# Decoder layer on one core: four slots for the early weight units, the compression layer spread over four column groups, and one projection job moved behind the first scores

### Which function is being tuned?

```python
def reference(x, mem, ...):
    h = rmsnorm(x, g_mix[l])
    q_nsa, kv_nsa, gate_nsa, p_rwkv, q_mem, merge_logits = _split(h @ w_in[l], IN_SPLITS)
    o_a = nsa_mixer(q_nsa, kv_nsa, gate_nsa, ...)   # cmp_pe, cmp_w1, cmp_b1, cmp_w2: the compression network
    o_b = rwkv7_mixer(p_rwkv, rwkv_shift_mix[l], ...)
    o_m = memory_mixer(q_mem, rmsnorm(mem, g_mem[l]), mem_w_kv[l], ...)
    branches = jnp.einsum('nbsc,ncd->bsnd', jnp.stack([o_a, o_b, o_m], axis=0), w_branch[l])
    gates = jax.nn.sigmoid((merge_logits + b_merge[l])...)
    x = x + jnp.sum(gates * branches, axis=2) @ w_out[l]
    x = x + moe_ffn(rmsnorm(x, g_ffn[l]), router_w[l], router_b[l], exp_w1[l], ...)
```

### Which lines change?

- The first eight weight units use four slots; the two new ones lie at the top of the on-chip memory, where nothing else lives yet. From the ninth unit on there are two slots as before.
- The first compression layer turns its operands round: the 32 columns of `R` (one of them zero) are held in the array, and 128 columns of weights go through. The product for (j, l) goes to one of four groups of 32 output partitions, by j and by l even or odd, in one bank (`hacc`). VectorE copies the bank, and one more product with a 0/1 matrix (`pick`) adds the even and odd parts and turns the result back (`hid`). It stands behind `shift 0`.
- `shift 12` moves from ahead of `cT` to between the first two scores jobs and the first `turn`. `cT` moves from ahead of `qkT` to behind `memT`.
- Three fills of `pat` and `dE` move from VectorE to GpSimd.
- For the last two units of attention the half projection job stands ahead of `values` instead of behind it.

```diff
--- before.py
+++ after.py
@@ -47,7 +47,7 @@
 GN_EPS = 64e-5
 EM05 = float(np.exp(-0.5))
 UNIT = 4096
-N1 = 2
+N1, EARLY_N1 = 2, 4
 UNITS2 = 6
 W2_AT = 4
 TWICE = (0, 1, 2, 3)
...
@@ -90,6 +90,7 @@
     put("upp", (ci < cj) * 1.0)
     put("uppi", (ci <= cj) * 1.0)
     put("eye", (ci == cj) * 1.0)
+    put("pick", (i // CH == cj // 32) * (i % 32 == cj % 32) * (cj % 32 < 31) * 1.0)
     put("heads", (i // DH == j // DH) * 1.0)
     put("before", (i < j) * 1.0)
     put("ones", np.ones((P, P)))
...
@@ -150,7 +151,7 @@
 def attention_jobs():
-    jobs = [("scores", 0), ("scores", 1)]
+    jobs = [("scores", 0), ("scores", 1), ("shift", 12)]
     for u in range(len(UNITS)):
         jobs += [("turn", u)] + ([("scores", u + 2)] if u + 2 < len(UNITS) else [])
         jobs.append(("values", u))
...
@@ -182,9 +183,9 @@
         + [("mT", q, t) for t in range(TT) for q in range(2)] + [("kc", t) for t in range(TT)]
         + [(w, t) for w in ("vg", "qm") for t in range(TT)] + [("kcT",)]
         + [(w, t) for w in ("km", "vm") for t in range(TT)]
-        + [("hid",), ("shift", 0), ("shift", 2), ("cmp2",), ("shift", 12), ("cT",)]
+        + [("hacc",), ("shift", 0), ("hid",), ("shift", 2), ("cmp2",)]
         + [("qkT", t, q) for t in range(TT) for q in range(3)]
-        + [("memT", w, t) for w in "qk" for t in range(TT)]
+        + [("memT", w, t) for w in "qk" for t in range(TT)] + [("cT",)]
         + attention_jobs()
         + [("vtok", t) for t in range(TT)]
         + [("tok", "k", t) for t in range(TT)] + [("ta", hh) for hh in range(2)] + [("tok", "b", t) for t in range(TT)]
...
@@ -205,7 +206,7 @@
 LATE_BANK = {("out", 0, 0): 0, ("out", 0, 1): 1, ("out", 1, 0): 2, ("out", 1, 1): 3, ("h2T", 0, 0): 4,
              ("h2T", 1, 0): 5, ("logits", 0): 6, ("h2T", 0, 1): 7, ("h2T", 1, 1): 4, ("logits", 1): 6,
              ("rank",): 7, ("count",): 5, ("gateT",): 4}
-LATE_BANK |= {job: 5 for job in FILL}
+LATE_BANK |= {job: 5 for job in [("shift", 12)] + FILL}
 for _u in range(len(UNITS)):
     LATE_BANK |= {("turn", _u): 0, ("scores", _u): 1 + _u % 2, ("values", _u): 3 + _u % 2}
 for _q in range(2):
...
@@ -227,6 +228,15 @@
             + [f"merge{n}" for n in range(6)] + [f"branch{n}" for n in BRANCHES] + ["out0", "out1"])
 W1_AT = {name: n for n, name in enumerate(W1_UNITS)}
+
+W1_SLOT = dict(zip(W1_UNITS, (0, 1, 2, 3, 0, 1, 2, 3)))
+W1_SLOT |= {name: n % N1 for n, name in enumerate(W1_UNITS[8:-2])}
+W1_USE, W1_BEFORE = {}, {}
+for _n, _name in enumerate(W1_UNITS[:-2]):
+    _same = [w for w in W1_UNITS[:_n] if W1_SLOT[w] == W1_SLOT[_name]]
+    W1_USE[_name] = len(_same)
+    W1_BEFORE[_name] = _same[-1] if _same else None
+
 SEMS = """mem_in const_in tables_in small_in out_in late_in x_out
  v_step s_step xsq_done xr_done xn_done pp_done wa_done xg_done
  qk_sq qk_ss qk_r qk_rot R_zero tanh_in tanh_out ge_done kc_sq kc_r kc_rot
...
@@ -353,7 +363,7 @@
         qk = A.take(TT, 12, DH)
         kcv = A.take(TT, 2, P)
         qm, km = A.take(TT, MH, MD), A.take(TT, MH, MD)
-        R = A.take(2, 16, 31)
+        R = A.take(2, 16, 32)
         kn0 = A.take(DH, parts=NC)
         late_at = A.at
         vg = A.take(TT, 280)
...
@@ -365,6 +375,7 @@
         rs, rr = A.take(24), A.take(24)
         rsm, rrm = A.take(16), A.take(16)
         gates = A.take(TT, NH * 3)
+        hacc = arena.tensor[:, A.at + 2:A.at + 2 + P]
         hbias, hx, hu, ge = A.take(2), A.take(2, 30), A.take(2, 30), A.take(2, 30)
         ctok, csq, crot = A.take(2, 2, DH, parts=NC), A.take(2, DH, parts=NC), A.take(2, DH, parts=NC)
         cs2, cr2 = A.take(2, parts=NC), A.take(2, parts=NC)
...
@@ -373,6 +384,7 @@
         shared = A.at
         rot1, rot2 = A.take(TT, 12, DH), A.take(TT, 12, DH)
         sqx = rot1.rearrange("p a b c -> p (a b c)")[:, 0:D]
+        w1_slots = slots + [arena.tensor[:, arena_size - n * UNIT:arena_size - (n - 1) * UNIT] for n in (2, 1)]
         A.at = shared
         sb_s, sb_e, sb_eT = A.take(2, 512), A.take(2, 512), A.take(2, 512)
         mx, nmx, sm, fac = A.take(2, 4), A.take(2, 4), A.take(2, 4), A.take(2, 4)
...
@@ -512,9 +524,9 @@
                     sp.dma_start(b1_sb.rearrange("p a b -> p (a b)"), ins["exp_b1"]).then_inc(s["late_in"], 16)
                     taken(sp, ("var", 1))
                     load(0, 0, 0)
-                if n >= N1:
-                    filled(sp, last[W1_UNITS[n - N1]])
-                sp.dma_start(slots[n % N1], ins["weights"][n]).then_inc(unit_in[n % N1], 16)
+                if W1_BEFORE[name]:
+                    filled(sp, last[W1_BEFORE[name]])
+                sp.dma_start(w1_slots[W1_SLOT[name]], ins["weights"][n]).then_inc(unit_in[W1_SLOT[name]], 16)
                 if n == 0:
                     sp.dma_start(const[:, EARLY:], ins["const"][:, EARLY:]).then_inc(s["tables_in"], 16)
                     sp.dma_start(ms, ins["mem"].rearrange(rows, p=P)).then_inc(s["mem_in"], 16)
...
@@ -610,6 +622,11 @@
             inv_sqrt(s["qk_ss"], 1, rr, rs, 24, s["qk_r"])
             inv_sqrt(s["qm_sq"], 1, rrm, rsm, 16, s["qm_r"])
             inv_sqrt(s["kc_sq"], 1, cr2, cs2, 2, s["kc_r"], NC)
+            taken(eng, ("cT",))
+            eng.memset(pat, 1.0).then_inc(s["pat_set"], 1)
+            eng.wait_ge(s["pat_set"], 1)
+            eng.memset(pat.rearrange("p (a b) -> p a b", a=16)[:, :, 0:1], 0.0).then_inc(s["pat_zero"], 1)
+            eng.memset(dE[:, :, 0:1], 0.0).then_inc(s["pat_zero"], 1)
             for t in range(TT):
                 b, used = BANK[("out", t, 1)]
                 inv_sqrt(bank_free[b], used + 1, rstd[:, 4 + t:5 + t], stat[:, 6 + t:7 + t], 1, s["x1_r"])
...
@@ -692,6 +709,7 @@
                 do(tt(qk[:, t], rot1[:, t], rot2[:, t], ALU.add), s["qk_rot"])
             do(cp(R[:, :, :, 30], pe_sb))
+            do(eng.memset(R[:, :, :, 31:32], 0.0))
             full(("kcT",))
             src = B(("kcT",)).rearrange("p (j c l two) -> p j two l c", j=2, c=16, two=2)
             n = 0
...
@@ -719,6 +737,8 @@
                 do(tt(f, f, bc(rrm[:, 8 * i:8 * i + 8], 2, MD), ALU.mult), s["qm_n"])
+            full(("hacc",))
+            free(cp(hacc, B(("hacc",))[:, 0:P]), ("hacc",))
             full(("hid",))
             hid = B(("hid",))[:, 0:64].rearrange("p (j c) -> p j c", j=2)
             do(tt(hbias, hid[:, :, 30], V("cmp_b1"), ALU.add))
...
@@ -834,10 +854,6 @@
                     shift_mix(0)
                 if u == 2:
                     shift_mix(2)
-                    do(eng.memset(pat, 1.0))
-                    settle()
-                    do(eng.memset(pat.rearrange("p (a b) -> p a b", a=16)[:, :, 0:1], 0.0))
-                    do(eng.memset(dE[:, :, 0:1], 0.0))
                 if u == 3:
                     shift_mix(4)
                     eng.wait_ge(s["wa_done"], 2)
...
@@ -850,6 +866,8 @@
                     shift_mix(8)
                     eng.wait_ge(s["decay_done"], 2)
                     settle()
+                    eng.wait_ge(s["pat_set"], 1)
+                    eng.wait_ge(s["pat_zero"], 2)
                     flat = dE.rearrange("p a b -> p (a b)")
                     do(eng.tensor_tensor_scan(flat, pat, flat, 0.0, ALU.mult, ALU.add), s["sums_done"])
                 if u == 8:
...
@@ -1191,14 +1209,13 @@
             eng.wait_ge(s["tanh_in"], 1)
             do(act_(hu, hu, ACT.Tanh, scale=0.7978845608028654), s["tanh_out"])
             shift(2)
-            shift(12)
-            full(("cT",))
-            free(cp(kcT, B(("cT",), DH)[:, 0:2 * NC].rearrange("p (g c) -> p g c", g=2)), ("cT",))
             for t in range(TT):
                 for q in range(3):
                     full(("qkT", t, q))
                     free(cp(qkT[:, 4 * q:4 * q + 4, t * P:(t + 1) * P],
                             B(("qkT", t, q), DH).rearrange("p (h n) -> p h n", h=4)), ("qkT", t, q))
+            full(("cT",))
+            free(cp(kcT, B(("cT",), DH)[:, 0:2 * NC].rearrange("p (g c) -> p g c", g=2)), ("cT",))
             def filler(u):
                 kind, ct = FILL[FILL_UNITS.index(u) // 2]
...
@@ -1250,6 +1267,7 @@
             exps(0)
             exps(1)
+            shift(12)
             for u in range(len(UNITS)):
                 full(("turn", u))
                 if u >= 2:
...
@@ -1363,9 +1381,8 @@
                 ins_.then_inc(bank_full[BANK[job][0]], 1)
             def weights(name):
-                n = W1_AT[name]
-                pe.wait_ge(unit_in[n % N1], 16 * (n // N1 + 1))
-                return slots[n % N1]
+                pe.wait_ge(unit_in[W1_SLOT[name]], 16 * (W1_USE[name] + 1))
+                return w1_slots[W1_SLOT[name]]
             def mm(o, lhsT, rhs, start=True, stop=True):
                 return pe.matmul(o, lhsT, rhs, start=start, stop=stop, skip_group_check=True)
...
@@ -1450,15 +1467,21 @@
                     taken(pe, ("mT", q, t))
             token_rows("km")
             token_rows("vm")
-            use(("hid",))
+            use(("hacc",))
```

(50 more changed lines are left out.)

### Where does the old version spend its time?

How to read it: one execution, slowest core, us unless ns; L and a number is a source line. 1 busy time by engine, 2 the same in 40 slices (tenths; PEclk the granted TensorE clock), 3 DMA queues, 4 the chain that set the end, 5 groups by cost and what they waited for, 6 DMA issues and landing times.

```text
span 1376.5 us, 18843 instructions
## 1 busy us (share of the span) xinstructions
PE 1290.4 (94%) x7744; PEld 652.5 (47%) x7744; DVE 402.2 (29%) x972; ACT 167.6 (12%) x394; POOL 13.3 (1%) x13
## 2 busy tenths in 40 slices
PE   6999999989999999998999998899988999999897
PEld 3558788777885443432434333233332334434332
DVE  4322566521362222221222122122221222222212
ACT  0002244332101000000000000000000000000000
POOL 0200000000000000000000000000000000000000
PEclk9998899999999899999999999999999999999999
DMA  7444121302568899999999999999999999999996
GB/s 291 152 175 183 49 75 62 111 16 71 215 250 343 369 366 427 428 428 427 427 428 427 428 427 428 428 428 428 427 427 428 428 427 428 428 428 427 427 427 272
DMA packets 33640, 456.22 MB, mean 331 GB/s; under 512 B 4126, under 2 KB 4510, under 8 KB 6206
## 3 DMA queue, kind: packets, MB, share of 16 engines
q1 hardware_dynamic: 33598, 455.61, 79.4%
HBM read 454.54 MB, written 1.05 MB: 331 GB/s over the span
## 4 chain that ended last, share of the span: by engine, by line
PE 69%; DMA 27%; DVE 2%; issue 1%; ACT 0%; SPq 0%; POOL 0%; DVEq 0%; POOLq 0%
PE banks L1371 66%; DMA arena<-experts 26%; PE banks L1374 3%; DVE arena L1071 1%; DMA arena<-weights 1%; DMA arena<-x 0%; DVE arena L757 0%; SPq L503 0%; ACT arena L1283 0%; ACT arena L1214 0%; DVE arena L634 0%; ACT arena L1258 0%; DVE arena L625 0%; DVE arena L837 0%; DVE arena L663 0%
## 5 line engine op out<-in xcount | busy, mean ns | idle before, releaser
L1371 PE MATMUL banks<-arena 128*64 128x512 f32 (+8 forms) x7208 | 1224.3, 442 | 64.9 <-DMA arena<-experts 44.1
L1371 PEld LDWEIGHTS banks<-arena 128*64 128x64 f32 (+4 forms) x7208 | 594.1, 155 | 630.5 <-issue 600.0
L1142 DVE COPY arena<-banks 128x512 f32<-128x512 f32 x32 | 22.1, 691 | 367.6 <-PE banks L1371 367.6
L1108 DVE TENSOR_TENSOR arena<-banks,arena 128x512 f32<-128x512 f32 x64 | 44.1, 689 | 213.2 <-PE banks L1374 213.2
L1374 PEld LDWEIGHTS banks<-arena 128*128 128x128 f32 (+3 forms) x536 | 60.0, 140 | 86.5 <-issue 83.2
L1374 PE MATMUL banks<-arena 128*128 128x128 f32 (+3 forms) x536 | 86.3, 287 | 14.9 <-DVE arena L647 10.9
L1348 ACT ACTIVATE arena<-arena 128x256 f32<-128x256 f32 x64 | 26.6, 416 | 575.6 <-DVE arena L1112 575.6
L1346 ACT COPY arena<-banks 128x512 f32<-128x512 f32 x64 | 37.5, 585 | 268.3 <-PE banks L1371 268.3
L1071 DVE TENSOR_TENSOR arena<-banks,arena 128x512 f32<-128x512 f32 x32 | 22.1, 692 | 97.8 <-PE banks L1371 97.8
L1116 DVE SCALAR_TENSOR_TENSOR arena<-arena 128x256 f32<-128x256 f32 x64 | 27.3, 426 | 17.9 <-ACT arena L1348 17.9
L1119 DVE SCALAR_TENSOR_TENSOR arena<-arena 128x256 f32<-128x256 f32 x64 | 27.3, 426 | 2.2
(11 more groups left out here) (166 smaller groups left out, 247.6 us busy)
## 6 DMA issues: line engine op xcount, KB each, us to landing
arena<-experts SPq DMA_DIRECT2D x192, 2048.0 KB, 24.8
arena<-weights SPq DMA_DIRECT2D x22, 2048.0 KB, 7.7
arena<-x SPq DMA_DIRECT2D x2, 512.0 KB, 4.4
arena<-mem SPq DMA_DIRECT2D x1, 1024.0 KB, 13.7
arena<-x SPq DMA_DIRECT2D x1, 1024.0 KB, 17.5
out<-arena SPq DMA_DIRECT2D x2, 512.0 KB, 4.4
arena<-const SPq DMA_DIRECT2D x1, 910.5 KB, 11.6
arena<-up SPq DMA_DIRECT2D x2, 256.0 KB, 16.9
```

The lines of the kernel that those rows point to most:

```text
L1108: eng.tensor_tensor(hb.rearrange("p (g c n) -> p g c n", g=2, c=4), psum[:, 6, :].rearrange("p (c g n) -> p g c n", g=2, c=4), bc(bias, 3, ...
L1142: eng.tensor_copy(osb, psum[:, 7, :]).then_inc(s["bank7_out"], 1)
L1371: return pe.matmul(o, lhsT, rhs, start=start, stop=stop, skip_group_check=True)
```

### How long did it take before?

| | |
|---|---|
| timed, median of 3 | 1371.84 us |
| profiled execution, its own time | 1378.57 us |
| span of the profile | 1376.5 us |
| TensorE busy, matmul | 1290.4 us (94%) |
| TensorE busy, weight load | 652.5 us (47%) |
| VectorE busy | 402.2 us (29%) |
| ScalarE busy | 167.6 us (12%) |
| chain that ended last | TensorE 69%, DMA 27%, VectorE 2% |
| mean rate of DMA | 331 GB/s |

### Faster or slower?

The kernel now needs 1.3% less time.

The changed kernel takes 1355.24 us (median of 4, 1351.97 to 1356.35) against 1372.27 us for the kernel before (median of 4, beside it on the same chip). The ratio is 0.9874, with a 95% interval of 0.9860 to 0.9888: 17.0 us less, and between 15.4 and 19.2 us by the interval. The profiled execution took 1356.35 us, its span is 1354.1 us. The spans of the two profiles differ by 22.4 us, more than the times do; the profiled execution of before, at 1378.57 us, was itself above the timed ones.

The account below looks back on a forecast made before the run. TensorE's own stream was taken to set the pace where the change acts. Gains of 5.2 + 2.2 + 1.4 + 1 + 0.5 = 10.3 us at best, less 1.5 us for clock drops that only move, gave 1363.0 us, range 1357.5 to 1369.0.

Parts of the forecast that it names:

- The extra weight slots should give almost nothing, since no wait on weights is among the long ones: Weight fetches: the extra slots gain almost nothing, as no wait on weights is among TensorE's long ones.
- The layer, with its weights there in time: First compression layer on four column groups: 5.2 us gained, 2.2 us more if the shift job keeps full clock.
- The wait of the first turn on the softmax: Ahead of the first turn: moved shift job covers 2.0 us, bare key transpose and copy cost 0.6, net 1.4 us.
- The clock in attention: Half clock at 142 us: dense work in the gap regains 1 us; 1.5 us off for drops that only move.
- The end of attention: Last two units of attention: the swapped order is worth perhaps 0.5 us.

Follow-up runs that it names:

- the move alone: Kernel before with shift 12 between the scores and the first turn, and the key transpose behind memT: 1368.28 us against 1371.91 us, ratio 0.9968.
- the dense gap: Kernel before with four useless products added between the second scores job and the first turn: 1370.61 us against 1371.91 us, ratio 0.9975.

### Why was the prediction too small, and its account of the slots wrong?

Forecast were 1363.0 us, a gain of 8.8 us, in a range of 1357.5 to 1369.0 us. Measured were 1355.24 us, a gain of 17.0 us (15.4 to 19.2). The direction was right; the time lies below the range.

**The main cause of the measured gain is that the shorter compression layer and the extra weight slots work together.** Four kernels show it. With the layer on four column groups alone the kernel took 1372.2 us (before: 1371.9; ratio 0.9989, 0.9972 to 1.0005). With four weight slots alone it took 1373.2 us (before, on that chip: 1372.3; ratio 1.0000, 0.9986 to 1.0015). With both it took 1362.4 us against 1372.3 (ratio 0.9918, 0.9886 to 0.9950). And the changed kernel without the slots (and without its two small side items, the fills on GpSimd and the swapped order in the last two units) stood at 1368.4 us against 1371.9, where the whole change reaches 1355.2. With two slots the weights of the shift job behind the layer can be fetched only once the last memory job is filled; the fetch takes 7.5 us. The old layer took 8.3 us and hid it (in the kernel before this fetch took 7.6 us and TensorE waited for no weights there), the new one takes 1.9 us and then TensorE waits 5.7 us and restarts at half clock. With four slots the unit is there in time.

**"The extra weight slots should give almost nothing, since no wait on weights is among the long ones": this step failed.** There is no such wait in the kernel before, and slots alone do give nothing. But the argument asked only which waits exist, not which fetch the removed 6 us had been hiding. By luck the sum was spared, because the forecast credited the layer with the whole stretch and the slots were in the change anyway; but its account of where the gain comes from was wrong, and a kernel with the layer alone, for which it implied 7.4 us, gained nothing measurable.

**The layer, with its weights there in time: mechanism right, size 0.8 us short.** Forecast were 64 instructions of 0.04 us, added up to 2.7 us (64 times 0.04 is 2.6), and 0.4 us for the extra product, a gain of 5.2 us, and 2.2 us more if the shift job behind it kept the full clock. In the trace the layer takes 1.9 us, 0.03 us for an instruction, and the stretch up to the eviction of the shift job shrinks from 17.40 to 9.02 us; the extra product costs 0.2 us of that later. So 8.2 us came where 7.4 were forecast. This agrees with the Trainium skill, "TensorEngine Tiling (Array Packing)", section "Performance Considerations", which advises swapping the held and the streamed operand and tiling by columns when the streamed dimension is at most 64: here it was 31 columns, and 8.3 us became 1.9. Part of that is the clock, which was at half for the last 2.7 us of the old layer; at full clock the old form started 20 instructions in 2 us, 0.1 us for each.

**The wait of the first turn on the softmax: right, 0.3 us short.** Forecast was a net gain of 1.4 us from the third shift job moved into it (2.0 us of wait covered, 0.6 us lost to the compressed keys' copy, which nothing hides any more). The wait has gone, the scores wait 0.4 us for the key copy, and the first turn is evicted 1.7 us sooner than with slots and layer alone (31.30 against 32.98 us from the last memory eviction).

**The clock in attention: this term failed by most of the miss.** Forecast were 1 us of gain from dense work in the gap ahead of the first turn and 1.5 us taken off for clock drops that only move, so -0.5 us together; no row stood behind the 1.5 us, and of three drops two went and one short one stayed. From the eviction of the first turn to that of the fifth it took 32.2 us before and 27.5 us after, 4.7 us less. The kernel before spent 20.5 us at half clock between 92 and 172 us, in three drops; the changed one spends 3.4 us, in one. One of the three sits at the old layer, the longest around the first turn, a short one behind the fourth. The first two begin in stretches in which TensorE had either narrow products (31 columns, 64 instructions in 8.3 us) or short transposes, scores of 15 columns and 2 us of standstill. That the gap ahead of the turn matters was tested by adding work alone: four useless products in it left one drop of 3.4 us in attention where there had been two, of 10.2 and 3.4 us, took 4.5 us off the way from the first shift job to the fifth turn and made the whole kernel 0.8 to 6.2 us faster (ratio 0.9975). With slots and layer but without the moved job the drop at the first turn stays, 6.8 us long, so it doesn't hang on the first drop alone. That kernel already has 2.6 of the 4.7 us, since its drop is shorter and the third one is missing; the other 2.1 us come with the moved job and the side items. Why it has the 2.6 us stays open. The Trainium skill, "TensorE: Matmul & The Clock Gate", Part 1, has a monitor of activity that halves the clock and lets it rise again with activity; the traces agree in the two levels, with granted clocks of 0.50 and 1.00 of full speed. Where it puts the lower level down to an idle engine, the measurement decides: at the old layer the clock fell while TensorE was busy for 2.00 of 2.00 us (100 to 102 us, granted clock 0.54).

**The end of attention: 1.4 us where 0.5 were forecast.** From the eviction of the last turn but one to the first behind attention it takes 12.75 us before and 11.35 us after. By the traces 0.6 us of it belong to the swapped order of the last two units, as forecast. The other 0.8 us come with the new layer, a term that the forecast did not have: every kernel with the new layer and the old order takes 11.9 us there, every one without it 12.7 to 12.8 us. The layer adds a job to the list by which banks are dealt out, so that later jobs get other banks, and a wait of 0.9 us of the transposes on a ScalarE instruction that empties a bank no longer shows. That the banks are the reason was seen in the waits and not tried.

Put together, by the traces: 8.2 us from layer and slots, 1.7 us from the covered wait, some 4.7 us from the clock in attention, 1.4 us from its end, and 0.3 us net in what lies between: 16.3 us up to the end of attention. Of these, 12.0 us came with slots and layer alone. The forecast of 8.8 us had the first two about right and nearly nothing of the other two: of the 7.5 us between it and these 16.3 us, 5.2 are the clock in attention, 0.9 its end, 0.8 the layer, 0.3 the wait and 0.3 the rest.

### What carries over to other kernels?

Before a stretch of computation is made shorter, look up which transfers start at its front and end inside it: a fetch that shows no wait may be hidden by exactly the work that goes, and then the shortening pays only together with an earlier start of the fetch. A change that "gives nothing" alone may be the half that makes another one pay, so try both alone and together. And where a stretch of short instructions with a wait in it is followed by work at half clock, put dense work from nearby into that stretch: it can pay more than the wait that it covers. Here the moved job, with the side items, brought 3.8 us up to the fifth turn (62.55 to 58.80 us), for a wait of 2.0 us.

### What did the runs show of the hardware that was not expected?

- TensorE lost its clock in a stretch in which it counted as fully busy: 64 product instructions of 31 columns each, with 128 columns of weights to load for each (busy 2.00 of 2.00 us from 100 to 102 us, granted clock 0.54). Four column groups did the same sums in 1.9 us, and no drop followed where the next weights were there in time.
- The same instructions in the same order got drops of different length: at the old layer 6.8 us in the trace of before, 10.2 us with slots alone, with the move alone and with the dense gap. This moves shift 0 by 1.6 us. It may be part of the spread of single runs of the kernel before, 1368.77 to 1380.59 us over 31 runs, and of that of the changed kernel, whose four runs had mean clocks of 0.980 to 0.989 and spans of 1354.1 to 1349.8 us.
- A standstill of 5.7 us does double harm: the clock fell to half within it, and the shift job behind it took about 9.4 us from its first product (104.35 us) to its eviction (113.72 us), against 7.1 us at full clock.
